# A decoder layer with 32 experts on one core: routing scratch moved, slot columns 64 wide, one spill on another queue

## The edit

The scratch of the routing moves to four other places of the arena, so that `eu[2]` is free when routing starts; its load is issued behind the other early loads. `SK` becomes 64 columns wide instead of 128 (a second copy `SKx` serves the table of further blocks), and each product with it is done twice, once for each half of the output's partitions. The last tile of `x1` is spilled by ScalarE's queue instead of SP's. Two chunks of the fourth expert's gate are issued earlier. TensorE does the first expert's gate ahead of the table of further blocks, and two `keep_warm` products instead of four.

```diff
-        R0 = [ZSo + 4160]
+        R0 = [0, 0]
+        def scratch_at(lo, hi):
+            R0[:] = lo, hi
...
-        SK = R(2, T5, P)
-        LG = R(T5, NG + NE)
+        scratch_at(C0 + CAT["cos"][0], C0 + CAT["sel8"][0])
+        SK = R(2, T5, SB)
         g1, i1 = R(1), R(1)
         c4, el = R(NG), R(NE)
         top_i = R(8)
+        scratch_at(E2o + 2 * EW, KKo)
+        LG = R(T5, NG + NE)
+        Osum = R(T5, NE)
+        ranked = R(2, NE)
+        VB = R(T5, 2, 2, NE)
+        scratch_at(Fo + 3 * EW + 2 * D2 + D, 53200)
         OH = R(2, T5, NE)
...
+        scratch_at(Fo + 3 * EW, Fo + 3 * EW + 2 * D2)
+        SKx = R(2, T5, SB)
+        VX = R(2, 2, T5, XB)
+        scratch_at(E2o + 2 * EW, KKo)
...
                 if step >= 2:
-                    c = slice(2 * (t - 1), 2 * t)
-                    sp.dma_start(eg3[:, c, :], wg[3][:, c, :]).then_inc(s["fourth_in"], 16)
+                    fourth_gate(t - 1)
+            def fourth_gate(t):
+                c = slice(2 * t, 2 * t + 2)
+                sp.dma_start(eg3[:, c, :], wg[3][:, c, :]).then_inc(s["fourth_in"], 16)
             for step in range(Q - 1):
                 spill_x1(step)
+            sp.wait_ge(s["x1_spilled"], 16 * (Q - 1))
+            fourth_gate(NT - 2)
             sp.wait_ge(s["h_made"], 2 * Q - 1)
             sp.dma_start(eu[1], wu[1]).then_inc(s["ew1u_in"], 16)
             sp.dma_start(ed[1][:, 1:4, :], wd[1][:, 1:4, :]).then_inc(s["ew1d_in"], 16)
             sp.dma_start(eg[2][:, 3:8, :], wg[2][:, 3:8, :]).then_inc(s["ew2g_in"], 16)
+            sp.dma_start(eu[2], wu[2]).then_inc(s["ew2u_in"], 16)
             sp.wait_ge(s["logits_made"], Q)
             sp.dma_start(ed2[3], wd[2][:, 3, :]).then_inc(s["ew2d_in"], 16)
-            spill_x1(Q - 1)
+            sp.wait_ge(s["x1_spilled"], 16 * Q)
             for k in range(1, 3):
                 sp.dma_start(ed3[k], wd[3][:, k, :]).then_inc(s["fourth_in"], 16)
-            sp.wait_ge(s["x1_spilled"], 16 * Q)
             sp.dma_start(eg3[:, 6:8, :], wg[3][:, 6:8, :]).then_inc(s["fourth_in"], 16)
             sp.wait_ge(s["route_step"], 3)
-            sp.dma_start(eu[2], wu[2]).then_inc(s["ew2u_in"], 16)
             sp.dma_start(ed2[2], wd[2][:, 2, :]).then_inc(s["ew2d_in"], 16)
...
+            def both(out, slots, codes, last):
+                for g in range(2):
+                    made = mm(out[g * SB:g * SB + SB], slots, codes, False, last)
+                return made
...
-                    last = mm(bank(3, 2, NE), SK[:, k, u, :], VB[:, u, k, :, :], False, step == Q - 1 and k == 1)
+                    last = both(bank(3, 2, NE), SK[:, k, u, :], VB[:, u, k, :, :], step == Q - 1 and k == 1)
...
-            keep_warm(4)
+            keep_warm(2)
             rows_step(0, 0, 0)
+            gate_step(0, 0, 0, first=True)
             pe.wait_ge(s["route_step"], 2)
             pads(bank(1, 2, XB))
             for k in range(2):
                 for t in range(Q):
-                    last = mm(bank(1, 2, XB), SK[:, k, t, :], VX[:, :, k, t, :], False, k == 1 and t == Q - 1)
+                    last = both(bank(1, 2, XB), SKx[:, k, t, :], VX[:, :, k, t, :], k == 1 and t == Q - 1)
             last.then_inc(s["table_made"], 1)
-            gate_step(0, 0, 0, first=True)
             up_step(0, 0)
...
             act.wait_ge(s["out_in"], 96)
             layer_norm(x1, 1, 0, after=x1_turned)
+            t = NT - 1
+            act.wait_ge(s["x_normed"], 2 * Q)
+            act.wait_ge(s["x1_spilled"], 16 * (Q - 1))
+            act.dma_start(X["x1"][t * P:t * P + P, :], x1[:, t, :]).then_inc(s["x1_spilled"], 16)
...
-                tt(SK[0:n, :, t, :], bc(slot[0:n, :], 1, 2), last1(rr[0:n, :, t, :], P), ALU.is_equal).then_inc(s["picked"], 1)
+                tt(SK[0:n, :, t, :], bc(slot[0:n, 0:SB], 1, 2), last1(rr[0:n, :, t, :], SB), ALU.is_equal).then_inc(s["picked"], 1)
...
-            tt(SK, bc(bc(slot, 1, Q), 1, 2), last1(s10, P), ALU.is_equal)
+            tt(SKx, bc(bc(slot[:, 0:SB], 1, Q), 1, 2), last1(s10, SB), ALU.is_equal)
```

More of the change, by code:

```diff
@@ L370, in R @@
             R0[0] += int(np.prod(dims))
-            assert R0[0] <= ZSo + SF * N
+            assert R0[0] <= R0[1]
             return v
         T5 = NT + 1
-        SK = R(2, T5, P)
-        LG = R(T5, NG + NE)
+        scratch_at(C0 + CAT["cos"][0], C0 + CAT["sel8"][0])
+        SK = R(2, T5, SB)
         g1, i1 = R(1), R(1)
@@ L379, in build @@
         top_i = R(8)
+        scratch_at(E2o + 2 * EW, KKo)
[4 more added lines that the diff above has]
+        scratch_at(Fo + 3 * EW + 2 * D2 + D, 53200)
         OH = R(2, T5, NE)
-        Osum = R(T5, NE)
         earlier = R(T5 + 1, NE)
-        ranked = R(2, NE)
         rr = R(2, T5, 1)
-        VB = R(T5, 2, 2, NE)
-        assert R0[0] <= ZSo + SF * N
-        R0[0] = E2o + EW
+        scratch_at(Fo + 3 * EW, Fo + 3 * EW + 2 * D2)
+        SKx = R(2, T5, SB)
+        VX = R(2, 2, T5, XB)
+        scratch_at(E2o + 2 * EW, KKo)
         q10, s10, b10, m10 = R(2, T5, 1), R(2, T5, 1), R(2, T5, 1), R(2, T5, 1)
@@ L390, in build @@
         eqx = R(2, T5, XB)
-        VX = R(2, 2, T5, XB)
         cnt, nx, incl, osx = R(NE), R(NE), R(NE), R(NE)
-        assert R0[0] <= ZSo + 4160
         xe, xe2 = [view(C0 + CAT["cos"][0] + k * XB * NE, XB, NE) for k in range(2)]
```

## What the kernel has to compute

```
def hier_moe(x, w_group, b_group, w_router, b_router, e_gate, e_up, e_down):
    xt = x.reshape(B * T, D)
    gl = xt @ w_group + b_group
    g_idx = jnp.argmax(gl, axis=-1)
    g_w = jax.nn.softmax(gl, axis=-1)[rows, g_idx]
    el = (xt @ w_router + b_router).reshape(n, N_GROUPS, EXPERTS_PER_GROUP)[rows, g_idx]
    top_v, top_i = lax.top_k(el, TOP_K)
    gates = g_w[:, None] * jax.nn.softmax(top_v, axis=-1)
    experts = g_idx[:, None] * EXPERTS_PER_GROUP + top_i
    ...
    # per expert e, on the rows xb routed to it (D 1024, hidden 512, float32):
    h = jax.nn.silu(xb @ e_gate[e]) * (xb @ e_up[e])
    return h @ e_down[e]
```

## The kernel as it stood

| what | value |
|---|---|
| time, median of 3 runs | 1278.53 us (1278.33 to 1280.03) |
| the profiled execution's own time, and its span | 1279.12 us, 1277.2 us |
| busy: PE, PEld, DVE, ACT, POOL | 1126.3, 779.2, 493.4, 227.7, 110.8 us |
| chain that ended last, by engine | PE 60%, DMA 29%, DVE 4%, issue 3% |
| chain from 700 us on, two largest | DMA of `e_up` 57.9%, PE L755 29.3% |
| bytes moved by DMA | 293.15 MB |
| DMA rate in the slices from 766 to 1213 us | 413 to 425 GB/s |
| the 32 gathers, median from issue to landing | 8.1 us |

### Profiler output for the unedited kernel

The page is one execution under the profiler, slowest core; times in us unless marked ns, Lnnn a source line. Parts: engine busy times, 40 slices in busy tenths (PEclk is TensorE's granted clock), DMA queues, the critical chain, the costliest instruction groups (busy, mean ns, idle before and its releaser), DMA issues.

```text
span 1277.2 us, 22105 instructions
## 1 busy us (share of the span) xinstructions
PE 1126.3 (88%) x9299; PEld 779.2 (61%) x9299; DVE 493.4 (39%) x981; ACT 227.7 (18%) x414; POOL 110.8 (9%) x97
## 2 busy tenths in 40 slices
PE   7999989999899998999998998999777777777776
PEld 4888857777578787877883555555444334444432
DVE  5644441775456576534333454111111111111117
ACT  5000010244421111112111121222111111111100
POOL 0400000000000000000001221111111111111100
PEclk9999978999899999998999998999999999999998
DMA  9632122122121101233648358999999999999985
GB/s 349 218 132 99 67 89 65 53 73 60 49 71 42 52 28 38 76 105 121 244 137 329 132 202 313 416 420 424 422 422 423 425 422 425 425 424 421 424 341 203
DMA packets 54186, 293.15 MB, mean 230 GB/s; under 512 B 10060, under 2 KB 12174, under 8 KB 42571
## 3 DMA queue, kind: packets, MB, share of 16 engines
q1 hardware_dynamic: 48930, 283.56, 56.8%
q0 software_dynamic: 5184, 8.54, 1.8%
HBM read 277.12 MB, written 24.23 MB: 236 GB/s over the span
## 4 chain that ended last, share of the span: by engine, by line
PE 60%; DMA 29%; DVE 4%; issue 3%; ACT 2%; DVEq 1%; SPq 0%; POOLq 0%; ACTq 0%
PE psum L755 58%; DMA arena<-in_e_up 26%; PE psum L760 3%; DVE arena L1649 2%; ACT arena L1395 1%; DVE arena L1652 1%; DMA arena<-scratch_x,arena 1%; DMA scratch_x<-arena 1%; DMA arena<-in_w_mem_kv 0%; DMA arena<-in_w_in 0%; ACT arena L1426 0%; DMA scratch_ya<-arena 0%; DMA scratch_sv<-arena 0%; DVE arena L2374 0%; DVEq L2375 0%
## 5 line engine op out<-in xcount | busy, mean ns | idle before, releaser
L755 PE MATMUL psum<-arena 64*64 64x64 f32 (+11 forms) x8792 | 1062.6, 336 | 127.3 <-DMA arena<-in_e_gate 30.9
L755 PEld LDWEIGHTS psum<-arena 64*64 64x64 f32 (+4 forms) x8792 | 725.6, 151 | 440.1 <-issue 209.0
L1649 DVE TENSOR_TENSOR arena<-arena,psum 128x256 f32<-128x256 f32 (+5 forms) x204 | 101.8, 502 | 394.5 <-PE psum L755 264.7
L1395 ACT ACTIVATE arena<-psum 128x512 f32<-128x512 f32 (+11 forms) x130 | 76.6, 614 | 581.8 <-PE psum L755 373.3
L1649 DVE TENSOR_TENSOR arena<-arena 128x512 f32<-128x512 f32 (+16 forms) x197 | 145.8, 754 | 31.3 <-PE psum L755 10.2
L760 PE MATMUL psum<-arena 128*128 128x128 f32 (+5 forms) x507 | 73.4, 278 | 12.7 <-DVE arena L1649 3.3
L760 PEld LDWEIGHTS psum<-arena 128*128 128x128 f32 (+5 forms) x507 | 54.1, 145 | 46.2 <-issue 32.7
L1649 DVE TENSOR_TENSOR arena<-psum,arena 128x256 f32<-128x256 f32 (+4 forms) x88 | 47.8, 551 | 76.1 <-PE psum L755 75.6
L2306 DVE COPY arena<-arena 128x1 uint32 (+1 forms) x32 | 4.9, 154 | 151.5 <-PE psum L755 151.5
L2443 POOL DMA_INDIRECT arena<-scratch_x,arena x32 | 32.8, 1025 | 252.0 <-DVE arena L2297 242.5
L1623 ACT ACTIVATE arena<-psum 128x256 f32<-128x256 f32 x32 | 12.3, 385 | 222.2 <-PE psum L755 222.2
(11 more groups left out here) (121 smaller groups left out, 220.7 us busy)
## 6 DMA issues: line engine op xcount, KB each, us to landing
arena<-in_e_up SPq DMA_DIRECT2D x32, 2048.0 KB, 36.6
arena<-in_e_gate SPq DMA_DIRECT2D x30, 2048.0 KB, 35.9
arena<-in_e_down SPq DMA_DIRECT2D x19, 2048.0 KB, 37.1
arena<-in_e_down SPq DMA_DIRECT2D x45, 512.0 KB, 34.4
arena<-in_w_in SPq DMA_DIRECT2D x24, 512.0 KB, 4.3
arena<-in_w_in SPq DMA_DIRECT2D x11, 1024.0 KB, 4.9
scratch_gates<-arena SPq DMA_DIRECT2D x24, 260.0 KB, 4.3
arena<-scratch_gates SPq DMA_DIRECT2D x8, 780.0 KB, 4.8
```

Source lines behind the costliest of these rows:

```text
L755: return pe.matmul(out, a, b, start=start, stop=stop)
L1395: return act.activation(out, a, ACT.Copy)
L1649: return v.tensor_tensor(out, a, b, op)
```

## Expected

Expert weight loads near 424 GB/s set the end, so only DMA idle before that stream counts. Landing unchanged at 778 us, copy 0.7 and table 0.8 us: sum +1.5 to +2 us, 1280.2 us, range 1275.8 to 1285.0.

## On the chip

About level: a run takes 0.40% more time than it did.

| | before | changed |
|---|---|---|
| median of 20 runs each | 1277.81 us | 1281.27 us |
| lowest and highest | 1268.95, 1282.05 us | 1276.42, 1287.3 us |
| ratio, 95% interval | | 1.0040 (1.0024 to 1.0056) |
| profiled execution: own time, span | 1279.12, 1277.2 us | 1278.53, 1276.4 us |

The change costs 0.40%, about 5.1 us (3.1 to 7.2 us): the means of the 20 runs are 1276.5 and 1281.7 us, while the medians lie 3.5 us apart. The two profiled executions do not show this in their spans, because a single execution of either kernel comes through the mixing sub-layer some microseconds earlier or later. So the spans are cut at two fixed marks: the issue of the reading back of `x0`, just ahead of the output projection, and the issue of the first load that waits for the first expert's up product.

A forecast was written before the change was run, and what follows sets the result against it.

The forecast's parts named there:

- moving 2.1 MB ahead gains nothing by itself: Third expert's up load, 4.9 us at 424 GB/s: moved early it only leaves longer idle before the load at 787.97.
- the gather's landing, put at 778 us, unchanged: First gather, ahead of the first expert: lands at 778 us as before, though spill and gather share engines with 2.1 MB more.
- a quick spill on its own queue: Last spill before the first gather: slots could be ready near 770.2, freeing up to 3 us.
- the heavier traffic: Spill and first gather share the engines with 2.1 MB more weights; gathers among a full stream take 8.1 us in median.
- no change beyond 0.2%: Whole kernel: time within 0.2% of the kernel before, chance 0.45.
- a clear small loss: Whole kernel: slower by over 0.2%, chance 0.35.
- a growth of 1.7 us: Whole kernel: the forecast's terms summed to +1.5 to +2 us.
- a copy of the turned rows that is no longer hidden: Behind the gather's landing, with the gate first: the copy, 0.7 us, is no longer hidden behind the table.
- doubled table products: Table of further blocks, behind the landing: twice as many products cost 0 to 2 us, say 0.8.
- the rival for a clear loss: Two fewer warming products: gate, table, part of up at half clock, some 4 us more, 1284.5 us; slower over 0.2%: 0.35.

## Review

### Why the prediction was partly right: no gain from the early load, but a landing misplaced by 4 us

- **Main cause of the 0.40% loss: contention on the DMA engines.** In the changed kernel more weights run beside the last spill of `x1` and the first gather, on which the first expert waits: 2.1 MB for the third expert are issued before the spill, and 1.0 MB for the fourth, which used to go out behind the spill's issue, now go out with another 0.5 MB when the spill lands. From the issue of that spill to the landing of that gather the kernel before took 13.39 us and the changed one 17.76 us. With only the third expert's load held until the landing it took 15.34 us; with both experts' loads held, 12.90 us, and the time was back at that of the kernel before (ratio 0.9997, 0.9971 to 1.0024, against 1.0040, 1.0024 to 1.0056). Over the eight traces the gather grows with what was issued, and the spill is long only where the third expert's load is early:

| weights issued | spill, us | gather, us |
|---|---|---|
| both held until the landing | 8.48 | 3.45 |
| 0.5 MB in the 1 us ahead of the gather (the kernel before, twice; spill on SP's queue) | 7.94, 7.68 | 4.48, 4.73 |
| 1.5 MB there (third expert's load held, or put back to its old place) | 8.18, 8.11 | 6.19, 6.42 |
| 1.5 MB there, and the third expert's load early (the changed kernel, and with four and eleven warming products) | 9.80, 10.57, 10.79 | 7.00, 7.12, 8.21 |

- **Right: moving 2.1 MB ahead gains nothing by itself.** The prediction held that the next load would still wait for the first up product, so that the DMA engines would only idle longer. The changed trace has them at shares of 0.02 and 0.10 for the 10 us from 775 to 785, and from that load to the end the span is as long as before: 489.64 against 489.23 us.
- **Wrong: the gather's landing, put at 778 us, unchanged.** The forecast let a quick spill on its own queue, worth up to 3 us, cancel the heavier traffic. There was no quick spill: on ScalarE's queue it took 8.1 to 8.5 us without the early load and 9.80 to 10.79 us with it, on SP's 7.7 to 7.9 us. Its issue came only 0.2 to 1.2 us sooner after the reading back of `x0`, a fixed mark ahead of the output projection. The gather went from 4.48 to 7.00 us; that 1.0 MB for the fourth expert moves beside it was not counted. Measured from the issue of the spill the landing came 4.4 us later. This is the step that failed. The most likely outcome was to be no change beyond 0.2% (chance 0.45); what came was a clear small loss (chance 0.35). The measured 1281.27 us lies within the range given, 1275.8 to 1285.0, and only 1.1 us above the 1280.2 us forecast, but that nearness is luck: a growth of 1.7 us was forecast, and 5.1 us were measured.
- **The Trainium skill, "DMA: Bandwidth & Descriptors", section "Issuing engines are not separate DMA queues",** states that DMAs started from different engines run on the same 16 DMA engines and interleave, and that a second issuing engine saves only issue time. The traces agree: the spill was no shorter on ScalarE's queue (8.11 to 8.48 us without the early load, against 7.68 and 7.94 us). By that statement the landing should have been forecast later, not unchanged.
- **Partly right: copy, table, clock behind the landing.** Forecast were 0.7 us for a copy of the turned rows that is no longer hidden, 0.8 us for doubled table products, and, in the rival for a clear loss, some 4 us for a half clock. From the landing to the load behind the first up product it took 1.82 us more. The copy added 0.68 us, as forecast. The table took 0.80 us less (1.62 us in the place of 2.42), so its term had the wrong sign. The clock was indeed at its lower level (0.50, which is 1.2 GHz, in 770 to 775, and 0.57 as a mean over 775 to 780): the turn took 1.13 us instead of 0.66, and the gate, from its first product to its sigmoid, 5.06 us, where at full clock the kernel before took 3.62 (and 3.73 for its second expert), so some 1.8 to 1.9 us and not 4. That the clock is the reason rests on these rows alone: no run with the gate first had all of it at full clock. With four and with eleven warming products it took 5.87 and 5.41 us, as the gather landed 6.6 and 1.85 us after the last of them. So four warming products in the place of two did not keep the clock up.
- **What stays open** is how the loss in time divides between the late landing and the clock. With eleven warming products and all loads early the ratio was 1.0007 (0.9981 to 1.0032), which overlaps both the interval of the changed kernel and that of the run with the loads held. Neither the order of gate and table nor the 1.0 MB for the fourth expert was put back alone, and a spill on SP's queue behind the early load was not tried. With all held loads and the new order the stretch from the reading back of `x0` to the load behind the up product (112.71 us) is 0.5 to 1.2 us longer than in the two traces before. Apart from the kernel before, each kernel has one trace.

### What to carry to other kernels

An early prefetch gains only if the stream behind it can start earlier too; find the event that releases the next load, and ask whether the prefetch brings that event forward or runs beside it. Here it ran beside the two small transfers that the event waited for, the last spill and the first gather, and a second issuing queue did not make the spill quicker (8.11 to 8.48 us against 7.68 and 7.94). A wait that is moved in a queue's order moves every load behind it: here 1.0 MB came to run beside the gather. Where executions differ by several microseconds in another stage, cut the traces at fixed marks: the routing stretch repeated within 0.7 us in two traces of the kernel before, while its times spread over 13 us.

### What the runs showed of the hardware

- A gather of 128 half rows took 3.45 us beside almost no other traffic (51 GB/s in all) and 7.00 us beside a stream that, with it, made 354 GB/s. The transfer that the wait names was here the victim of other loads. The lengths did not go by the rate (298 GB/s with 4.48 us, 306 GB/s with 6.19 us); they rose with the bytes issued in the microsecond ahead of it (0, 0.5 and 1.5 MB: 3.45, 4.48 and 6.19 us).
- Idle pauses of TensorE, and the clock behind them. After 1.37 us without work ahead of the turn, the kernel before went on at full clock (its turn 0.66 us) and straight into the table's products. After 1.85 us, the run with eleven warming products did its turn at full clock, was idle for 0.69 us more until the rows were copied, and then showed 0.69 in the stretch of its gate.
- Doubling small products by splitting their output into two halves of 64 partitions cost no time that these traces show: 42 table instructions, 40 of them with 64 columns of weights, within 1.62 us, where 22 with 128 columns had taken 2.42 us.
